# Hybrid decoder step on one core: the 256 tokens of the first group as two groups of 128

### Which function is being tuned?

```python
xn = rms_norm(x, norm1_g)
q, k, v, xl, ga, gl = split(xn @ w_in)            # 2048 -> 7168 columns
att = diff_attention(rope(q), rope(k), v)         # causal; the samples also read a cache of 2048 tokens each
lru = rglru(causal_conv(xl))                      # a recurrence along the tokens
m = sigmoid(ga) * (att @ w_att_up) + sigmoid(gl) * (lru @ w_lru_up)
h = x + m @ w_out
xt = rms_norm(h, norm2_g)
q = (xt @ peer_wq).reshape(t, 8, 2, 128)          # 8 heads
# per head: top 16 of 128 keys, twice; top 16 of the 256 sums -> 16 experts of 16384, with a gate
u = peer_u[eid]                                   # (t, 128, 2048): 128 expert rows per token
coef = gate * gelu(einsum('tkd,td->tk', u, xt))
y = rms_norm(h + einsum('tk,tkd->td', coef, peer_v[eid]), final_g)
```

### Which lines change?

Blocks 0 and 1 become groups of their own, so there are three groups and each weight is read three times. Stage 8 runs once for each of the two, and each time normalises and transposes the input of the group that follows. A gather of blocks 0 and 1 waits for its own head of 16 columns, where before it waited for the whole routing of both blocks. The planned columns move; 68 of them are now in the passes of block 1, up to the stage 1 of the last group. VectorE's columns at the start of stage 1 now stand before its first copies there. Buffers are placed anew.

```diff
-TBS = [[0, 1], [2, 3, 4]]
-GN = [256, 256 + NS]
+TBS = [[0], [1], [2, 3, 4]]
+GN = [P, P, 2 * P + NS]
...
-                if tb >= 2 and table == 0 and j % 16 == 0:
-                    g_.wait_ge(s_route, (0, PH, 2 * PH)[tb - 2] + j // 16 + 1)
+                if table == 0 and j % 16 == 0:
+                    if tb < 2:
+                        g_.wait_ge(s_routed, PH * tb + j // 16 + 1)
+                    else:
+                        g_.wait_ge(s_route, (0, PH, 2 * PH)[tb - 2] + j // 16 + 1)
...
         def stage1(g, columns):
-            PN = 256
+            PN = (P, P, 2 * P)[g]
+            samples = g == LASTG
...
                     if columns:
-                        g_.wait_ge(s_routed, 1)
-                        g_.wait_ge(s_tr, 4 * (4 + NBG[1]))
                         fetch_for(g_, sum(columns))
...
+                    if columns:
+                        use_some(v, columns[0])
+                    if samples:
+                        v.wait_ge(s_tr, 4 * 7)
...
         def stage3(g, columns):
...
-                    if g:
+                    if g == LASTG:
                         load_cache(g_, 0)
-                        fetch_for(g_, columns * len(its))
+                    fetch_for(g_, columns * len(its))
...
-        def stage8():
+        def stage8(g, columns):
+            late = TBS[g + 1]
...
+                    for tb in late:
+                        if tb == 3:
+                            sp_.wait_ge(s_rows01, 2)
+                        sp_.dma_start(late_x[tb][:rows(tb)], xp[tb] if tb < TB else xsm).then_inc(s_x[tb], 16)
...
                 def _(v):
+                    v.wait_ge(s_g2, 16 * (g + 1))
+                    v.scalar_tensor_tensor(Xn[g], h0[:, g, :], rstd[:, g:g + 1], gfb0, ALU.mult, ALU.mult).then_inc(s_rows01, 1)
                     for head in range(PH):
...
-                        did(v.scalar_tensor_tensor(eid0.rearrange("p (b m) -> p b m", b=2)[:, :, cols],
-                                                   pk[:, 0, 0:2], float(NK), pk[:, 1, 0:2], ALU.mult, ALU.add))
-                        settle()
-                    v.wait_ge(s_g2, 16)
-                    for b in range(2):
-                        ins = v.scalar_tensor_tensor(Xn[b], h0[:, b, :], rstd[:, b:b + 1], gfb0, ALU.mult, ALU.mult)
-                    ins.then_inc(s_routed, 1)
-                    v.wait_ge(s_routed, 1)
+                        v.scalar_tensor_tensor(eid0[:, cols], pick[:, 0, :], float(NK), pick[:, 1, :],
+                                               ALU.mult, ALU.add).then_inc(s_routed, 1)
+                        v.wait_ge(s_routed, k0 + head + 1)
+                        use_some(v, columns)
...
         run(stage0)
-        run(stage1(0, None))
-        run(stage2(0, 0))
-        run(stage3(0, 0))
-        run(stage5(0, 0))
-        run(stage6(0, 0))
-        run(stage7(0, 0))
-        run(stage8(), stage1(1, [6] + [8] * 8))
-        run(stage2(1, 4))
-        run(stage3(1, 2))
-        run(stage4(19, 7))
-        run(stage5(1, 10))
-        run(stage6(1, 6))
-        run(stage7(1, 8))
+        for g in range(2):
+            if g == 0:
+                run(stage1(0, None))
+            run(stage2(g, (0, 2)[g]))
+            run(stage3(g, (0, 2)[g]))
+            run(stage5(g, (0, 4)[g]))
+            run(stage6(g, (0, 1)[g]))
+            run(stage7(g, (0, 2)[g]))
+            run(stage8(g, (0, 0)[g]), stage1(g + 1, ([0] + [1] * 8, [4] + [6] * 8)[g]))
+        run(stage2(2, 4))
+        run(stage3(2, 2))
+        run(stage4(17, 5))
+        run(stage5(2, 9))
+        run(stage6(2, 6))
+        run(stage7(2, 8))
         run(stage9())
```

More of the change, by code:

```diff
@@ L156, in build_trunk @@
         WH = at(W_AT, 8192, "p (s k n) -> p s k n", s=2, k=DC // 2)
[L157 to L161, removed]
+        W2 = [at(o, 4096, "p (k n) -> p k n", k=DC) for o in (0, X1_AT + DC * P, KV_AT)]
+        xnT = [at((XN_AT, X1_AT, X1_AT)[g], DC * GN[g], "p (k t) -> p k t", k=DC) for g in range(3)]
+        lruT = [at((L_AT, 40000, L_AT)[g], LB * GN[g], "p (n t) -> p n t", n=LB) for g in range(3)]
+        attT = [at(A_AT, AC * GN[g], "p (h t) -> p h t", h=AC) for g in range(3)]
+        mT = [at(F_AT, DC * GN[g], "p (k t) -> p k t", k=DC) for g in range(3)]
         kT = at(KV_AT, NG * T, "p (g t) -> p g t", g=NG)
@@ L188, in build_trunk, with h_of @@
         g08 = small(1)
+        st = small(3 * 8, "p (b c) -> p b c", b=3)
+        def h_of(tb):
+            return (h0[:, 0], h0[:, 1], h1[:, 0], h1[:, 1], h1[0:NS, 2])[tb]
         def rows(tb):
@@ L309, in use_rows @@
                 row, act = ring[SLOT[c]], slot_col(acts0, acts1, tb, j)
+                if table == 0 and tb < 2 and j == 0:
+                    v.wait_ge(s_rows01, tb + 1)
                 v.wait_ge(s_row[SLOT[c]], 16 * NTH[c])
@@ L364, in transposed_norm @@
         def transposed_norm(k, tbs, src, dst, gcol, junk2):
-            before = (0, 2, 4, 7)[k]
-            first = (0, 2, None, 4)[k]
+            before = (0, 1, 2, 3, 4, 7)[k]
+            first = (0, 1, None, 2, None, 3)[k]
             nb, lo = len(tbs), tbs[0]
@@ L427, in xnT_part @@
         def xnT_part(tb, d):
-            g, first = (0, tb * P) if tb < 2 else (1, (tb - 2) * P)
+            g, first = (tb, 0) if tb < 2 else (2, (tb - 2) * P)
             return xnT[g][:, d, first:first + rows(tb)]
         squares, evac_scalar, scale, scale_block, evac_vector, turn = transposed_norm(
-            0, [0, 1], lambda tb: xs[:rows(tb), tb, :], xnT_part, 0, junk)
+            0, [0], lambda tb: x0, xnT_part, 0, junk)
         stage0 = Part()
@@ L437, in _ @@
             def _(sp_):
[L438 to L444, removed]
+                sp_.dma_start(x0, xp[0]).then_inc(s_x[0], 16)
+                sp_.dma_start(const, io["const"]).then_inc(s_const, 16)
+                sp_.dma_start(gains[0:16, :], io["norm1_g"][0].rearrange("(k p) -> k p", p=P)).then_inc(s_prm, 16)
+                sp_.dma_start(gains[16:32, :], io["norm2_g"][0].rearrange("(k p) -> k p", p=P)).then_inc(s_prm, 16)
+                sp_.dma_start(gains[32:33, :], io["subln_g"]).then_inc(s_prm, 16)
                 for e in range(2):
                     load_half(sp_, e, w_in[:, :, COL_L:COL_L + 512])
-                for tb in range(2, 5):
-                    sp_.dma_start(xs[:rows(tb), tb, :], xp[tb] if tb < TB else xsm).then_inc(s_x[tb], 16)
             @block.scalar
@@ L473, in _ @@
                 ins.then_inc(s_lamw, 1)
-                for tb in range(2):
-                    scale_block(v, tb, xs[:, tb, :])
+                scale_block(v, 0, x0)
                 v.wait_ge(s_gT, 1)
@@ L481, in _ @@
                 v.wait_ge(s_pTe, 1)
-                for tb in range(2):
-                    evac_vector(v, tb, tb)
+                evac_vector(v, 0, 0)
             @block.tensor
@@ L492, in _ @@
                 ins.then_inc(s_pT, 1)
-                for tb in range(2):
-                    turn(pe, tb, tb, xs[:, tb, :])
+                turn(pe, 0, 0, x0)
         s_xl, s_xle, s_pad = sem("xl_tile"), sem("xl_evac"), sem("conv_rows")
@@ L680, in _ @@
                     if g:
-                        act.wait_ge(s_rel, 1)
-                        act.activation(gate0, gate0, ACT.Exp).then_inc(s_gexp, 1)
+                        act.wait_ge(s_rel, g)
+                        gates = gate0[:, P * (g - 1):P * g]
+                        act.activation(gates, gates, ACT.Exp).then_inc(s_gexp, 1)
                     for c in range(8):
@@ L756, in _ @@
                                                    carry[:, n, 3:4] if g else 0.0, ALU.mult, ALU.add)
-                        if g == 0:
+                        if not samples:
                             ins.then_inc(s_lru, 1)
@@ L774, in _ @@
                         v.wait_ge(s_lru, 8 * g + n + 1)
-                    if g == 0:
+                    if not samples:
                         steps_v.did(v.tensor_copy(carry[:, :, 0:3], xlP[:, :, PN:PN + 3]))
-                        steps_v.did(v.tensor_copy(carry[:, :, 3:4], lruT[0][:, :, PN - 1:PN]))
+                        steps_v.did(v.tensor_copy(carry[:, :, 3:4], lruT[g][:, :, PN - 1:PN]))
                         steps_v.settle()
             return block
-        qT = [at(W_AT, NH * GN[g], "p (h t) -> p h t", h=NH) for g in range(2)]
+        qT = [at(W_AT, NH * GN[g], "p (h t) -> p h t", h=NH) for g in range(3)]
         rtmp = at(W_AT + 2304, 2 * 4 * 192, "p (b a g e) -> p b a g e", b=2, a=4, g=24)
@@ L905, in stage3 @@
             its = [(h, qb) for h in range(NH) for qb in TBS[g][:2]]
-            b0 = 16 * g
+            b0 = NH * NB0[g]
             def q_cols(qb):
-                return slice((qb % 2) * P, (qb % 2 + 1) * P)
+                first = (qb - TBS[g][0]) * P
+                return slice(first, first + P)
             with Part() as block:
@@ L1312, in _ @@
                     for i, tb in enumerate(tbs):
```

(117 more changed lines are left out.)

171 lines of the change are left out of this document (85 added, 86 removed).

### What did one profiled run look like?

How to read it: one execution, slowest core, us unless ns; L and a number is a source line. 1 busy time by engine, 2 the same in 40 slices (tenths; PEclk the granted TensorE clock), 3 DMA queues, 4 the chain that set the end, 5 groups by cost and what they waited for, 6 DMA issues and landing times. The chain is left out here.

```text
span 4141.1 us, 30468 instructions
## 1 busy us (share of the span) xinstructions
PE 3370.6 (81%) x11423; PEld 2047.2 (49%) x11423; DVE 2638.7 (64%) x3803; ACT 617.9 (15%) x1518; POOL 1483.3 (36%) x868
## 2 busy tenths in 40 slices
PE   8989999989757988889999692113899986899990
PEld 6478874863244333467753471113544446544430
DVE  1350001658997666554566689998767779866668
ACT  2430000112223222100000101223200014200010
POOL 0000000015546555243455436884233222322236
PEclk9989999999878999899999895555799985799995
DMA  5334444459989999899989787996599988899999
GB/s 197 110 116 156 149 156 143 134 225 369 374 307 370 424 419 417 309 340 366 361 334 385 301 301 318 416 414 280 241 420 415 423 356 284 324 423 424 423 422 375
DMA packets 326933, 1317.23 MB, mean 318 GB/s; under 512 B 19541, under 2 KB 155382, under 8 KB 197634
## 3 DMA queue, kind: packets, MB, share of 16 engines
q0 software_dynamic: 124416, 939.58, 55.9%
q1 hardware_dynamic: 201582, 375.35, 24.9%
q10 hardware_dynamic: 788, 0.36, 0.0%
HBM read 1308.38 MB, written 6.83 MB: 318 GB/s over the span
## 5 line engine op out<-in xcount | busy, mean ns | idle before, releaser
L295 POOL DMA_INDIRECT area<-in_peer_u_dram,area x544 | 954.5, 1755 | 1912.1 <-DVE area L1638 882.1
L312 DVE CUSTOM_DVE_ANT_0 area<-area 128x2048 f32<-128x2048 f32 x544 | 1229.9, 2289 | 285.7 <-DMA area<-in_peer_u_dram,area 281.5
L1902 PE MATMUL PS<-area 128*128 128x512 f32 x2048 | 879.3, 592 | 0.0
L318 DVE SCALAR_TENSOR_TENSOR area<-area 128x2048 f32<-128x2048 f32 x288 | 677.1, 2351 | 197.2 <-DMA area<-in_peer_v_dram,area 171.8
L295 POOL DMA_INDIRECT area<-in_peer_v_dram,area x288 | 486.9, 1691 | 675.0 <-DVE area L318 558.4
L1902 PEld LDWEIGHTS PS<-area 128*128 128x128 f32 x2048 | 389.1, 190 | 489.8 <-issue 489.8
L1888 PE MATMUL PS<-area 128*128 128x64 f32 x1024 | 243.0, 425 | 334.3 <-issue 233.5
L1241 PE MATMUL PS<-area 128*128 128x256 f32 (+1 forms) x2048 | 477.5, 396 | 22.0 <-DMA area<-in_w_in_dram 16.9
L1241 PEld LDWEIGHTS PS<-area 128*128 128x128 f32 x2048 | 392.3, 192 | 104.9 <-DMA area<-in_w_in_dram 17.4
L1888 PEld LDWEIGHTS PS<-area 128*128 128x128 f32 x1024 | 225.7, 329 | 352.7 <-issue 262.3
L1298 DVE TENSOR_TENSOR area<-area,PS 128x256 f32<-128x256 f32 (+1 forms) x32 | 14.0, 437 | 464.7 <-PE PS L1251 464.7
(11 more groups left out here) (305 smaller groups left out, 2659.4 us busy)
## 6 DMA issues: line engine op xcount, KB each, us to landing
area<-in_peer_v_dram SPq DMA_DIRECT2D x128, 1024.0 KB, 9.1
area<-in_w_in_dram SPq DMA_DIRECT2D x56, 2048.0 KB, 8.0
area<-in_w_out_dram SPq DMA_DIRECT2D x16, 2048.0 KB, 8.1
area<-in_peer_wq_dram SPq DMA_DIRECT2D x16, 2048.0 KB, 9.1
area<-in_w_att_up_dram SPq DMA_DIRECT2D x16, 1024.0 KB, 5.5
area<-in_w_lru_up_dram SPq DMA_DIRECT2D x16, 1024.0 KB, 8.1
area<-in_peer_u_dram,area POOLq DMA_INDIRECT x544, 10.2
area<-in_x_prompt_dram SPq DMA_DIRECT2D x8, 1024.0 KB, 7.2
```

Of the source, the lines that this page charges most:

```text
L295: g_.indirect_dma_start(ring[SLOT[c]], None, io[("peer_u", "peer_v")[table]][0], bass.IndirectOffsetOnAxis(ap=slot_col(eid0, eid1, tb, j), ...
L312: v.tensor_tensor_reduce(row, row, Xn[(0, 1, 0, 0, 1)[tb]], 1.0, 0.0, ALU.mult, ALU.add, act).then_inc(s_used, 1)
L318: v.scalar_tensor_tensor(dst, row, act, dst, ALU.mult, ALU.add).then_inc(s_used, 1)
L1902: ins = pe.matmul(PS[:, 4 * b + q, :], spread[i // 32][:, i % 32, P * b:P * (b + 1)], vrows[n % 3][:, 512 * q:512 * (q + 1)], start=False, ...
```

### What were the times without the change?

| what | value |
|---|---|
| measured time | 4144.82 us (4141.89 to 4148.14) |
| span of the profiled execution | 4141.1 us |
| PE, DVE, ACT, POOL busy | 81%, 64%, 15%, 36% |
| bytes moved, mean rate | 1317.23 MB, 318 GB/s |
| gathers (software queue) | 939.58 MB, 55.9% of the 16 DMA engines' span |
| weights and the rest (hardware queue) | 375.35 MB, 24.9% |

### What did the forecast say?

It took TensorE to bound the first 256 tokens, DMA and VectorE together the second group. From 4,145 us, plus 225 for the later last group, minus 100 given back, it predicted 4,270 us, range 4,170 to 4,370.

### Faster or slower?

The kernel now needs 3.3% more time.

The changed kernel takes 4279.06 us, the median of 4 runs (4277.14 to 4291.16), against 4146.14 us for the kernel before, beside which it ran: a ratio of 1.0328 with a 95% interval of 1.0313 to 1.0343.

What follows compares the result with a forecast made beforehand.

Steps and rivals of the forecast that it cites:

- A 128-column matmul costs TensorE half of a 256-column one: TensorE in the split first group: a 128-column record follows the next after 111 ns, a 256-column one after 218 ns.
- nearly nothing: What TensorE was said to pay for splitting the first group, which reads every weight once more, about 109 MB.
- A chunk of weights takes 7.8 us: Stages with two slots: a 2 MB half-chunk feeds PE for 7.1 us but lands in 8.0 us, so about 7.8 us.
- Block 0's pass ends at 520 us: First block: 25 us of start, 145 us projection, recurrence and attention, 350 us gates, merge, output and routing; together 520 us.
- Block 1's pass costs 95 us more for its 68 gathers: Second block: about 495 us again, plus some 95 us because 68 gathers share DMA and VectorE with it.
- The last group starts 225 us later: Start of the last group: near 1,110 us instead of 885 us, 225 us later.
- 100 us come back later: Last group's stages: about 35 us and 35 us, 10 us in the merge, 20 us of the routing heads; 100 us back.
- The 35 us forecast for the samples' attention: The 505 us stage: 16 columns leave it, at 2.5 us each about 35 us back.
- The way to the other side: Fixed chains hide, small groups end by 1,000 us, every column returns 2.5 us: about 4,090 us; chance of faster 0.13.

### Why was the prediction right?

The prediction was 4270 us, made of a last group that starts 225 us later and 100 us given back after that. Measured were 4279 us, 237 us and 89 us.

*The main cause.* Halving the tokens of a group halves TensorE's work on each weight but not the weight's bytes, and the early gathers then compete with those bytes for the DMA engines. With an eighth of the weights' bytes in the two small passes, and the same early columns, the kernel took 4163.66 us (one run, with old weights in the rest of each slot) instead of 4279.06: some 115 of the 133 us go with the bytes. The merge stage of the pass of 256 tokens, in a window of the kernel before (columns: start:end and length, busy us of PE, PEld, DVE, ACT, POOL, granted clock, DMA share, GB/s):

```profile
263.00:598.00 335.00, 333.47 (x1536) 292.94 (x1536) 34.37 (x51) 15.45 (x34) 0.00 (x0) 0.99 0.47 153
```

The weights hold the DMA engines for 0.47 of 335 us. With 128 tokens and no gather in it the stage takes 183 us, and they hold them for 0.94. With 32 columns in it, the stage takes 244 us: the weights' packets take 165 us of the engines' time and the gathers' 88, together 253. Of the 241 us that the two small passes take more than the one pass of 256 (1069.4 against 828.3):

- 82 us are left when seven eighths of the weights' bytes and all early columns are taken away: what each pass pays again.
- 34 us come with the whole weights (944.3 against 910.5).
- 33 us come with the 68 columns when the weights are an eighth (943.6 against 910.5), 29 of them in block 1's attention with the rotation before it.
- 92 us appear only when both are there (1069.4 - 910.5 - 33.8 - 33.1): gathers and weights waiting for each other. By the stages' starts in the timeline of PE, 55 of them are in block 1's merge, 15 in its output stage and 13 in block 0's routing.

Against that, what follows is 89 us shorter and the kernel's first pass starts 4 us sooner; 241 - 89 - 4 = 148 us, the difference of the profiled executions. The columns lengthened the small passes by 125 us and shortened the rest by 78, so moving them early was a loss of its own: with no columns in the small passes the kernel took 4240 us, a ratio of 1.0242 (1.0225 to 1.0259) to the kernel before, against the change's 1.0328 (1.0313 to 1.0343).

The waits of PE in block 1's pass of the changed kernel show the weights, and VectorE in the attention (line, what it waited for, us in total, times, longest):

```profile
PE PS L1249 <- DMA area<-in_w_in_dram: 28.4, 5, 10.1
PE PS L944 <- DVE area L990: 22.8, 8, 4.8
PE PS L1345 <- DMA area<-in_w_out_dram: 19.1, 5, 8.4
...
PE PS L1259 <- DMA area<-in_w_lru_up_dram: 10.2, 2, 5.8
```

The pass of 256 tokens had one long wait on a load, 8.6 us for the experts' keys, which the changed kernel has too. With these gaps of up to 10 us the mean granted clock of block 1's merge is 0.88 of 2.4 GHz, and PE's busy time for 1552 records 196 us; without the columns there is 0.98 and 177 us. Whether the lower clock lengthened the merge is not shown, since its DMA engines are full.

*A 128-column matmul costs TensorE half of a 256-column one.* Right for one record: 112 ns against 218. The Trainium skill, "TensorE: Matmul & The Clock Gate", section "Step-by-step: what each phase is for", says that the next weights load while the present matmul runs; the trace agrees, as in block 1's merge without columns the weight loads (PEld) are busy 176 and the matmuls 177 of 183 us. But TensorE did not pay "nearly nothing" for the split: with an eighth of the weights' bytes and no early columns its busy time was 832 us in the two passes (411 and 421) against 788 in the one (window 25 to 853 us), at a mean granted clock of 0.95 against 0.98. That is 44 of the 82 us, 13 of them in the merge.

*A chunk of weights takes 7.8 us, as its load lands after 8.0 us and feeds 7.1 us of matmuls.* This gap hardly showed: the merge of block 0, 24 chunks of 64 records, took 181 us, or 7.5 us a chunk, and 178 us, or 7.4, with an eighth of the bytes. A 2 MB load there took 9.2 us to land, more than a chunk's pace, so consecutive loads overlapped.

*Block 0's pass ends at 520 us.* It ended at 495. Forecast and measured passes differ by 46 us without the columns (990 against 944). With an eighth of the weights' bytes and no columns, against the pass of 256, the two passes together pay 28 us more in routing (11 of them one wait for its weights), 16 in the recurrence and projections, 8 in attention, 13 in the merge and 17 in the norm and the gaps between stages.

*Block 1's pass costs 95 us more for its 68 gathers, which share DMA and VectorE with it.* Near: the columns lengthened both passes by 125 us, 110 of them in block 1's (596 against 486 us), and both reasons show. In the merge (61 us) and the output stage (17 us) it is DMA: with an eighth of the weights' bytes the merge of block 1 takes 185 us with the same 32 columns in it, and 244 us with whole weights. In the attention with the rotation before it (33 us) it is VectorE, for which fewer bytes change nothing. Windows of block 1's attention: the changed kernel, the one with an eighth of the bytes, and the one with no early columns:

```profile
604.00:664.00 60.00, 32.83 (x140) 26.04 (x140) 56.85 (x93) 16.77 (x53) 34.42 (x18) 0.56 0.76 276
571.00:631.00 60.00, 32.81 (x140) 26.27 (x140) 57.17 (x93) 17.02 (x53) 34.88 (x18) 0.58 0.76 280
585.00:613.00 28.00, 20.46 (x140) 16.51 (x140) 17.64 (x59) 16.98 (x53) 0.00 (x0) 0.94 0.03 11
```

VectorE is busy 57 of 60 us, 40 of them on 18 columns.

*The last group starts 225 us later.* It started 237 us later, and that this is so near is in part luck. The forecast start, 1110 us, was 20 us too late, by passes sized too long and columns priced too low. It was counted from 885 us, the first gathers, where the last group's first matmul stands at 853 us in the kernel before: 32 us the other way.

*100 us come back later, at 2.5 us a column in the stages that hold them.* 89 came back against the kernel before, but not where it was said: about 48 us in the last group's first stage (35 forecast), 15 in the samples' attention (35), 10 in the merge (10) and 19 in the last stage with the routing heads (20), less 2 in output and norm. That the first two misses partly cancel is luck as well. With the same change and only the columns' plan differing, 68 columns gave back 78 us, 1.15 us each: 32 us for 18 in the first stage, 16 for 16 in the samples' attention, 9 for 8 in the merge and 24 for 26 in the last stage, less 4 in output and norm. The other 11 us separate the kernel before from the one with three groups and no early columns, and are no more than the spread of one kernel's executions (4277 to 4291 us). The 35 us forecast for the samples' attention was the mis-sized term. The sum also strays from its own price: 18 and 16 columns at 2.5 us are 45 and 40 us, not 35 and 35, and the 26 columns of the last stage are part of the 68 (42 stand ahead of it). No run shows a column giving back 2.5 us.

*The way to the other side* needed both small passes done by 1000 us and 2.5 us back for every column. They ended at 1090 us, and it was 1.15 us. Without early columns they did end at 967 us, but then no column is moved out of the last group.

### What carries over to other kernels?

Before work is moved into "idle" time, work out how idle that time is after the change: cutting a group of tokens in two doubles the share of DMA that the weights take, and in the merge here it went from 0.47 to 0.94. Price moved work twice, by what it adds where it goes and by what it frees where it came from; here a column cost 1.8 us in the early passes and gave back 1.15 us. Starting the producer earlier did nothing here: its ring of 6 slots was full 87 us before the consumer's plan used the first one.

### What did the runs show of the hardware?

The weights' short packets use the DMA engines less well than the gathers' long ones. The DMA view of the changed kernel in block 1's merge, 664 to 908 us (packets and MB; then queue, packets, MB, share of the engines' time):

```profile
DMA packets 56065, 89.60 MB, mean 367 GB/s; under 512 B 1088, under 2 KB 50240, under 8 KB 51634
...
q1 hardware_dynamic: 51074, 53.19, 67.5%
q0 software_dynamic: 4975, 36.17, 36.2%
```

The weights' packets are 1.04 KB on average (53.19 MB in 51074), and the engines' time that they took is 0.675 x 244 = 165 us, or 323 GB/s; the gathers' are 7.3 KB and reach 410 GB/s. The Trainium skill, "DMA: Bandwidth & Descriptors", section "Specifications", gives 512 B as the smallest transfer at line rate; here packets of twice that size ran at about four fifths of the rate of the long ones, and the measurement decides. Gathers beside them are not the reason: with no columns in the small passes the same merge's weights ran at 319 GB/s (54.51 MB in 0.933 of 183 us). Nor is it the queue. From 3150 to 3300 us the weights' queue of the changed kernel carries rows of `peer_v`, in packets of 7.3 KB:

```profile
q1 hardware_dynamic: 3065, 22.23, 35.5%
```

That is 22.23 MB in 0.355 x 150 = 53 us, or 417 GB/s. No run changed the packets' size alone, so whether it is the size or how the short rows lie in memory is not shown.
